# Expert stage of a hybrid decoder: waits moved, and down-projection weights loaded as neighbouring rows

## The diff under test

Four things are edited. The wait for the scatter of the token rows (tok_sent) goes from the head of ScalarE's expert stage to the load of the next job's tokens at unit 10. ScalarE and VectorE split a pair's transposed hidden values in step T_AT instead of the step behind it. TensorE's call of the transposes stands ahead of the unit's matmuls. And a down unit is 256 neighbouring rows of the weights, of which partition q holds rows 2q and 2q+1 (8 KB in one piece) where it held rows q and 128+q (two pieces of 4 KB); the transposes then take every second column of hid.

```diff
-T_AFTER = (11, 23, 33, 37)
+T_AT = (11, 23, 33, 38)
...
-        e_dn = moe_w_down[0].rearrange("e (k p) n -> e p k n", p=P)
+        e_dn = moe_w_down[0].rearrange("e (u p r) n -> e p u (r n)", p=P, r=2)
...
                     if D_AT[p] <= k < D_AT[p] + D_UNITS[p]:
-                        lo = 8 * p + 2 * (k - D_AT[p])
-                        return e_dn[e][:, lo:lo + 2, :], D
+                        return e_dn[e][:, 4 * p + k - D_AT[p]:4 * p + k - D_AT[p] + 1, :], UW
...
# ScalarE, expert_pair
-                        if k == T_AFTER[NPAIR - 1] + 1:
+                        if k == T_AT[NPAIR - 1]:
                             hid_hi_pair(j, NPAIR - 1)
...
                         if k == TOK_LOAD_AT and not final_job:
+                            act.wait_ge(tok_sent, 4 * 16)
                             act.dma_start(tok[:], tok_rows[bass.ds(P * j + P, P), :]).then_inc(tok_loaded, 16)
                         if not (final_job and k + MLEAD >= JU):
                             moe_hi(i, JU * b + k + MLEAD)
-                        if k - 1 in T_AFTER[:NPAIR - 1]:
-                            hid_hi_pair(j, T_AFTER.index(k - 1))
+                        if k in T_AT[:NPAIR - 1]:
+                            hid_hi_pair(j, T_AT.index(k))
...
             tokens_hi(0)
-            act.wait_ge(tok_sent, 4 * 16)
             act.wait_ge(njobs_ready, 1)
...
# VectorE, expert_pair
-                        if k == T_AFTER[NPAIR - 1] + 1:
+                        if k == T_AT[NPAIR - 1]:
                             hid_lo_pair(j, NPAIR - 1)
...
-                        if k - 1 in T_AFTER[:NPAIR - 1]:
-                            hid_lo_pair(j, T_AFTER.index(k - 1))
+                        if k in T_AT[:NPAIR - 1]:
+                            hid_lo_pair(j, T_AT.index(k))
...
# TensorE, hidden_T
+                hid_rows = hid[:].rearrange("p (i q r) -> p i r q", q=P, r=2)
                 for n in range(2 * GU_UNITS[p]):
-                    last = t_.transpose(banks2[3][:, n * P:(n + 1) * P], hid[:, n * P:(n + 1) * P], ident[:])
+                    last = t_.transpose(banks2[3][:, n * P:(n + 1) * P], hid_rows[:, n // 2, n % 2, :], ident[:])
...
# TensorE, expert_pair
+                        if k in T_AT:
+                            hidden_T(j, T_AT.index(k))
                         for p in range(NPAIR):
...
                             if D_AT[p] <= k < D_AT[p] + D_UNITS[p]:
                                 expert_out(u, n, k - D_AT[p], p)
-                            if k == T_AFTER[p]:
-                                hidden_T(j, p)
```

## The program it belongs to

```python
def _swiglu(xn, w_gu, w_down):
    gate, up = jnp.split(xn @ w_gu, 2, axis=-1)
    return (jax.nn.silu(gate) * up) @ w_down

def _moe(xn, router, w_gu, w_down):
    logits = (xn @ router).astype(jnp.float32)
    top_v, top_i = lax.top_k(logits, TOP_K)
    w = jax.nn.softmax(top_v, axis=-1)
    gates = jnp.sum(w[..., None] * jax.nn.one_hot(top_i, N_EXPERTS, dtype=jnp.float32), axis=-2)
    y = jnp.zeros_like(xn)
    for e in range(N_EXPERTS):
        y = y + gates[..., e:e + 1].astype(xn.dtype) * _swiglu(xn, w_gu[e], w_down[e])
    return y
```

## Where the time went without the edit

| | |
|---|---|
| time, median of 3 | 1493.03 us (1493.01 to 1494.3) |
| time of the profiled execution | 1491.78 us, its span 1490.0 us |
| granted TensorE clock, mean | 0.988 |
| TensorE matmul busy | 1435.9 us, 96% of the span |
| VectorE busy | 1124.1 us, 75% |
| ScalarE busy | 936.0 us, 63% |
| DMA | 454.23 MB, mean 305 GB/s |
| loads of expert gate and up units | 224 of 1024 KB, 7.3 us to landing |
| loads of expert down units | 112 of 1024 KB, 8.1 us to landing |
| chain that ended last | PE 89%, DVE 4%, ACT 3%, issue 2% |

### Profiler output for the unedited kernel

How to read it: one execution, slowest core, us unless ns; L and a number is a source line. 1 busy time by engine, 2 the same in 40 slices (tenths; PEclk the granted TensorE clock), 3 DMA queues, 4 the chain that set the end, 5 groups by cost and what they waited for, 6 DMA issues and landing times.

```text
span 1490.0 us, 19900 instructions
## 1 busy us (share of the span) xinstructions
PE 1435.9 (96%) x7427; PEld 1210.3 (81%) x7427; DVE 1124.1 (75%) x851; ACT 936.0 (63%) x734; POOL 55.4 (4%) x74
## 2 busy tenths in 40 slices
PE   6979999999999799999999999999999999999997
PEld 5969999988877588788788888878878878878885
DVE  5775444574455588888888888879888888888995
ACT  4844434354344477777677777777767767777763
POOL 1202000020000200000000000000000000003000
PEclk8999999999999899999999999999999999999999
DMA  9459555587224299999999999999999999999991
GB/s 312 144 169 368 196 170 196 170 312 232 84 72 161 105 390 372 356 390 390 366 354 404 370 360 385 379 342 403 377 358 396 379 373 365 389 373 354 410 388 80
DMA packets 164122, 454.23 MB, mean 305 GB/s; under 512 B 9576, under 2 KB 52688, under 8 KB 164048
## 3 DMA queue, kind: packets, MB, share of 16 engines
q1 hardware_dynamic: 153344, 422.66, 77.1%
q0 software_dynamic: 6048, 22.02, 3.9%
q10 hardware_dynamic: 4656, 8.49, 1.6%
HBM read 429.54 MB, written 23.59 MB: 304 GB/s over the span
## 4 chain that ended last, share of the span: by engine, by line
PE 89%; DVE 4%; ACT 3%; issue 2%; ACTq 1%; DMA 1%; POOL 0%; DVEq 0%; POOLq 0%; SPq 0%
PE bank L1105 28%; PE bank L1107 28%; PE bank L1106 27%; PE bank L1363 2%; PE bank L1263 1%; DVE hid_lo L1023 1%; ACT alt_hi L594 1%; PE bank L1261 1%; ACT w_hi L594 1%; PE bank L1286 1%; DVE alt_lo L1009 0%; PE bank L1371 0%; ACT w_hi L395 0%; PE bank L1276 0%; DVE x L712 0%
## 5 line engine op out<-in xcount | busy, mean ns | idle before, releaser
L1009 DVE TENSOR_TENSOR w_lo<-raw,w_hi 128x2048 fp32r<-128x2048 f32 x249 | 565.1, 2288 | 75.9 <-ACT w_hi L594 75.7
L594 ACT ACTIVATE w_hi<-raw 128x2048 fp32r<-128x2048 f32 x249 | 474.9, 1917 | 140.0 <-PE bank L1107 133.2
L1105 PE MATMUL bank<-w_hi,act_lo 128*128 128x512 f32 x720 | 281.8, 391 | 0.0
L1106 PE MATMUL bank<-w_lo,act_hi 128*128 128x512 f32 x720 | 280.4, 389 | 0.0
L1107 PE MATMUL bank<-w_hi,act_hi 128*128 128x512 f32 x720 | 280.3, 389 | 0.0
L666 DVE TENSOR_TENSOR w_lo<-raw,w_hi 128x2048 fp32r<-128x2048 f32 x68 | 156.9, 2308 | 133.5 <-ACT w_hi L395 133.3
L1009 DVE TENSOR_TENSOR alt_lo<-raw,alt_hi 128x2048 fp32r<-128x2048 f32 x84 | 192.3, 2289 | 62.7 <-ACT alt_hi L594 62.2
L1105 PE MATMUL bank<-act_hi,w_lo 128*128 128x256 f32 x608 | 174.2, 287 | 11.3 <-DVE act_lo L683 11.3
L594 ACT ACTIVATE alt_hi<-raw 128x2048 fp32r<-128x2048 f32 x84 | 160.9, 1916 | 36.0 <-PE bank L1107 33.4
L1107 PE MATMUL bank<-act_hi,w_hi 128*128 128x256 f32 x608 | 172.6, 284 | 0.0
L1106 PE MATMUL bank<-act_lo,w_hi 128*128 128x256 f32 x608 | 172.6, 284 | 0.0
(11 more groups left out here) (268 smaller groups left out, 1737.9 us busy)
## 6 DMA issues: line engine op xcount, KB each, us to landing
raw<-in_moe_w_gu SPq DMA_DIRECT2D x224, 1024.0 KB, 7.3
raw<-in_moe_w_down SPq DMA_DIRECT2D x112, 1024.0 KB, 8.1
raw<-in_mlp_w_gu SPq DMA_DIRECT2D x22, 1024.0 KB, 5.1
raw<-in_mlp_w_down SPq DMA_DIRECT2D x11, 1024.0 KB, 5.0
raw<-in_lru_w_in SPq DMA_DIRECT2D x8, 1024.0 KB, 12.2
tok_rows<-zeros POOLq DMA_DIRECT2D x16, 512.0 KB, 10.5
raw<-in_w_kvf SPq DMA_DIRECT2D x8, 1024.0 KB, 5.4
y_rows<-zeros POOLq DMA_DIRECT2D x16, 512.0 KB, 10.2
```

Of the source, the lines that this page charges most:

```text
L594: a.activation(moe_slot(g)[0], raw[:, u % RAW, :], ACT.Copy).then_inc(hi_done, 1)
L1009: v.tensor_tensor(lo, raw[:, u % RAW, :], hi.bitcast(f32), ALU.subtract).then_inc(lo_done, 1)
L1105: t_.matmul(dst, l_lo, r_hi, start=start, stop=False)
L1106: t_.matmul(dst, l_hi, r_lo, start=False, stop=False)
```

## On the chip

The kernel now needs 1.2% less time.

The changed kernel took 1476.6 us (median; 1473.4 to 1478.1) against 1493.5 us before in the same set of runs: a ratio of 0.9883, 95% interval [0.9866, 0.9901], so the gain is clear of the noise. Its profiled execution took 1473.38 us, with a span of 1471.6 us and a mean granted clock of 0.992.

A forecast was written before the change was run, and what follows sets the result against it. The prediction took TensorE to bound the kernel, with two gaps to remove: 10.2 + 1.9 + 5.6 = 17.7 us, from 1493.0 to 1475.3 us. It predicted 1475.5 us, range 1471 to 1481, faster at 0.94.

The forecast's parts named there:

- Head of the expert stage: Start of the expert stage: moving ScalarE's scatter wait to unit 10's token load gains 10.2 us idle plus 1.9 us slow matmuls.
- Third pair of each job: In each job: the third pair's hidden halves, made a unit earlier, save TensorE 0.67 us idle, 5.6 us in 8 jobs.
- the halves would be ready 3 us ahead of use: Third pair in a job: hidden halves made a unit earlier should be ready near 973, 3 us before use.
- Strided transposes: Transposes of hid in the jobs: reading every second column was taken at the same cost as before.
- the doubling of the pitch: Strided transposes: 0.10 us pitch doubles, 224 of them add 22 us, about 1498 us; thought unlikely, slower overall 0.04.
- 8 KB pieces: Down loads of the expert stage: larger pieces hit loads that TensorE does not wait for, gain about 0.

## Afterwards

### Why the prediction was right, and which terms were mis-sized

**Main cause.** Two waits held TensorE, which bounds the kernel, and moving them freed it. With the two moves alone (the wait for the scattered token rows, and the split of a pair's transposed hidden values one step earlier) the kernel took 0.9858 of the time before, against 0.9883 and 0.9872 in two sets of runs of the whole change. The rest of the change, the neighbouring rows and the strided transposes, alone took 1.0011 of the time before. The traces put sizes to it: the head of the expert stage gave 12.4 us, and a job of the expert stage (from the third pair's transposes in one job to those in the next) took 120.32 us before, 119.39 us with both moves and 119.65 us with the whole change.

**Head of the expert stage: forecast 12.1 us, held.** The prediction said that ScalarE waited there for rows that only a later load needs, that TensorE idled 10.2 us for it and then ran ten matmuls at half clock. With the wait for the token rows alone moved, 13.3 us went (11 to 16 by the interval). By the two profiled executions, 10.3 us of pause and 2.1 us of slow matmuls went. In the changed kernel's trace the table load comes 14.5 us sooner, VectorE's half of the fourth unit is done at 508.31 us, and the next unit's first matmul starts at 508.52 us. The forecast had said 508.7 and 509, on the old trace's time, which runs 0.6 us later. Its own numbers, VectorE free at 505.5 us and 2.29 us for the split, give 507.8 us; VectorE in fact stood idle for 1.17 us ahead of the split, and only 0.2 us were left between its end and the matmul. The clock's part: ahead of the slow stretch TensorE had stood still for 10.2 us, and its ten matmuls from 519.4 to 523.7 us were granted 0.50 of the clock (1.2 GHz). Without the pause the same window has 20 matmuls at 1.00 (2.4 GHz).

**Third pair of each job: right mechanism, too small a size.** The prediction said that ScalarE and VectorE split the third pair's transposed hidden values one unit too late, and took TensorE's listed idle time for it, 5.6 us in 8 jobs. The runs show more. From the last matmul before such a gap to the second behind it 1.40 us pass (975.79 to 977.19), and two steps at the usual pitch of 0.23 us would be 0.46 us. That leaves 0.94 us for the gap, and a job is in fact 0.93 us shorter without it (119.39 us for 120.32). The gap in the last job is 0.29 us longer, so the eight cost 7.7 us. The profile's wait row shows less because a matmul's recorded 0.39 us run past the start of the next by 0.16 us, which covers the head of any pause, and because the first matmul behind a pause holds the engine 0.1 us longer. It was not ScalarE alone that was late, either: VectorE's half (hid_lo), for which TensorE waited, started only at 975.50 us, when VectorE's own half of unit 37 was done, though ScalarE's half had ended at 974.18 us. The change moves both. With the split alone moved, the stage was 7.5 us shorter in the trace, and 10.8 us (8.7 to 12.7) went by the timed runs. The forecast that the halves would be ready 3 us ahead of use held: in the changed kernel VectorE's half (hid_lo) ended 3.6 us ahead of the first matmul that reads it.

**Strided transposes: the step that failed.** The prediction took "transposes of every second column ... at the same cost". Their weight loads went from 140 to 209 ns, and eight transposes from 0.79 to 0.87 us between starts, in all 2.2 us. It also named the doubling of the pitch (22 us) as the way to a slower kernel. The direction was that of the trace, at a tenth of the size: of the 224 x 0.069 = 15.5 us that the weight loads grew by, all but 2.2 us stayed hidden behind the matmuls around them. The Trainium skill's page "SBUF — State Buffer", in the part "Door 1: The DMA port swizzle", says of SBUF's 16-byte cachelines: "So how far you can stride for free depends on dtype: 4 fp32, 8 bf16, 16 int8." The trace does not agree for weight loads: at a stride of 2 fp32 they took half as long again (140 to 209 ns). The measurement decides. The stride is all that the new layout costs. With plain transposes put back into the changed kernel the median was 2.2 us lower, which is inside the intervals, but in the traces a job fell from 119.65 to 119.38 us, the length that it has with both moves and the old layout (119.39 us).

**8 KB pieces: forecast 0, held.** The prediction said that no wait of TensorE hangs on the down loads. The packets fell from 164,122 to 149,786, and a job took 119.38 us with 8 KB pieces and 119.39 us with 4 KB, both with plain transposes. The down loads landed in 7.7 us instead of 8.1, but they also took 7.5 and 7.7 us in two kernels with 4 KB pieces.

**The sum.** 17.7 us were forecast and 16.9 us measured by medians (17.5 by the ratio). That it came out so near is partly luck. Two errors cancel: 2.1 us too little of gain for the eight gaps, and 2.2 us of cost for the transposes that was put at nothing. The four timed runs of the changed kernel also spread over 4.7 us.

### What to carry to other kernels

Ask of each wait on an in-order engine which later instruction needs it, and put it there. A wait at the head of a stage stops all that the queue holds behind it, and it may cost TensorE its clock as well. Measure a gap of TensorE as the distance between starts less the usual pitch, not by the idle column. And take a larger DMA piece only where loads are late: here it bought nothing, and the stride that it forced on the transposes was paid for with slower weight loads.

### What the runs showed of the hardware

- LDWEIGHTS of 128x128 f32 from SBUF: 140 ns (138 to 142) with neighbouring columns, 209 ns (195 to 209) with every second. Eight transposes in a row took 0.79 and 0.87 us.
- After a pause of 10.2 us TensorE ran 4.3 us at 0.50 of its clock (1.2 GHz). After a pause of 2.05 us at a loop turn it went on at a pitch of 0.43 us and a granted clock of 0.50 from 742 to 745 us; the pauses of 1.71 us at the other loop turn and of 0.67 us in a job left it at 0.23.
- The size of the pieces, 4 or 8 KB, made no difference to loads of 1 MB over 128 partitions: with the queue full they landed in 7.5 to 8.1 us with 4 KB pieces (four kernels) and in 7.6 to 7.9 us with 8 KB (four profiles of three kernels).
- Idle time that the profile lists for TensorE was less than what it cost: 0.67 us listed were 0.93 us of time.
